# Weights of the modulation and of the first input projection stored in DRAM tile by tile

## The chip, the cores and the metric

The kernel runs on the 8 cores of one Trainium2 chip, one program on all of them with different data. The metric is the device time in microseconds of the slowest core; lower is better.

## The reference, cut to what matters

Two layers of a hybrid backbone are applied to four latent sequences of 1024 tokens (cores 0 to 3) and to sixteen prompts of 256 tokens (four prompts on each of cores 4 to 7). `D_MODEL` is 1024, `DEPTH` is 2.

```python
def _layer(x, mod, lp, ctx):
    sh1, sc1, g1, sh2, sc2, g2 = jnp.split(mod, N_MOD, axis=-1)
    y, cache = _mixers(x * (1 + sc1) + sh1, lp, ctx)
    x = _layer_norm(ALPHA * x + g1 * y, lp['ln1_g'], lp['ln1_b'])
    f = _conv_ffn(x * (1 + sc2) + sh2, lp)
    x = _layer_norm(ALPHA * x + g2 * f, lp['ln2_g'], lp['ln2_b'])
    return x, cache

# in _mixers: one projection for attention, RG-LRU and the convolution branch
proj = h @ lp['w_in']
q, k, v, xb, xc = jnp.split(proj, IN_SPLITS, axis=-1)

# in reference, for each layer l
mod_ctx = (jax.nn.silu(c_ctx) @ w_mod[l] + b_mod[l])[None, None, :]
mod_lat = (jax.nn.silu(c) @ w_mod[l] + b_mod[l])[:, None, :]
```

`w_mod` is (2, 1024, 6144) and `w_in` is (2, 1024, 2304), in float32. The change concerns how these two are stored; what is computed stays.

## The kernel before, in words

Activations are held transposed, features on the 128 partitions and 1024 tokens along the free dimension: `xT` in float32 and `hT` (the modulated input) in bf16, both as 8 blocks `kc` of 128 features. TensorE multiplies weight blocks of 128x128 (bf16) by 128x512 pieces of `hT`; `th` is the half of the tokens.

**Weights** come in tiles of a fixed order, the list of `weight_tiles()`. A tile is `kc` blocks of 128 rows by `ncols` columns, most often 8 by 512. Four slots of the buffer `wsl` are used in turn (tile i in slot i % 4). All loads into `wsl` are DMAs that GpSimd (POOL) issues, and they turn float32 in DRAM into bf16 in SBUF; so a tile that the profile lists with 1024 KB is 2048 KB in DRAM. Before a load GpSimd waits until TensorE has finished with the tile that held the slot (`w_end`), and TensorE waits in `pe_weights` for the tile to land. The names are: `("mod", l, j)`, twelve tiles of `w_mod` a layer; `("win", l, j)`, five tiles of the input projection, whose columns are sorted on the host into `w_in_ext`; then `fa`, `mb`, `out`, `up` and `dn` for the rest.

**Where a tile lies in DRAM** is set by `weight_source`. Tiles with an offset lie in one flat tensor `wts`, written on the host as (partition, k, column): one run per partition, 16 KB of float32 for an 8x512 tile. The 24 `mod` tiles and the five `("win", 0, j)` tiles have no offset. They are cut out of `w_mod` and `w_in_ext` in their matrix layout, where one row of a tile is 2 KB (1 KB for the tile with 256 columns) and lies 24 KB, or 9 KB, from the next row; a tile is 1024 such runs.

**The opening** is `pe_program` up to the first projection. SyncE issues first `ident`, `vecs`, then `cond`, `flag`, `h0`, `stk` (each a small table with 128 rows), then the eight 512 KB blocks `x0` to `x7` of the input. GpSimd issues `mod` tiles 0 to 3, the tables `ropec` and `ropes` (256 KB each in bf16), then `("win", 0, 0)` when TensorE is done with `mod` tile 0, `("win", 0, 1)` when it is done with tile 1, `maskb` and `lruw`, and `("win", 0, 2)` after `mod` tile 2. TensorE's order is written out by hand:

```python
FIRST = ("x0", "m0", "x1", "x2", "x3", "x4", "x5", "x6", "m1", "x7", "m2", "m3")
```

`x` is the transposition of a block of the input (8 transposes, L138), `m` the 32 matmuls of a `mod` tile with `scond` (L135, one column each). ScalarE and VectorE copy the transposes out of PSUM into `xT`. After `m3` VectorE adds the bias and forms `der` (L144, L147), then ScalarE and VectorE write `hT` (L141, L147), and the 160 matmuls of the projection follow (`pe_attn_in`, `ps<-sb_hT,sb_wsl`), 64 of them on tile `("win", 0, 0)`. GpSimd's and SyncE's next work waits for the last block of `hT`.

**Later** the `mod` tiles 4 to 11 of each layer are used in small pieces between the attention's tiles (`pe_attn`), with one slot coming free about every 9 us, while SyncE stores `nk`, `nv` and `xT` (to `xk`). The four `mod` tiles for layer 1 are loaded and used around layer 0's down projection.

The profile shows two DMA queues: q0 (software_dynamic) carries what GpSimd issues, q1 (hardware_dynamic) what SyncE issues. It counts packets, which are called records here, since each is one run as written into SBUF: 1 KB for a tile of `w_mod` (1024 records), 8 KB for an 8x512 tile of `wts` (128 records), 4 KB for a block of the input (128 records).

Of the kernel before, what the change touches and what calls it, by code (L numbers as in the profile page):

```python
# [12 lines left out]
D = 1024  # L13
T = 1024
DEPTH = 2
# [16 lines left out]
for _n, _w in [("bmod", 48), ("lcw", 16), ("lcb", 4), ("lba", 8), ("lbx", 8), ("llam", 8), ("cw", 128),  # L32
# [5 lines left out]

WIN_CHUNKS = ["kA", "v", "q0", "q1", "q2", "q3", "xb0", "xb1", "xb2", "xb3",
              "a0", "g0", "a1", "g1", "a2", "g2", "a3", "g3"]  # L40
NWIN = len(WIN_CHUNKS) * 128
WIN_TILES = [(0, 512), (512, 256), (768, 512), (1280, 512), (1792, 512)]
SWAP16 = list(range(16, 32)) + list(range(16))

# [14 lines left out]
def weight_tiles():  # L59


    names = []
    for l in range(DEPTH):
        if l == 0:
            names += [(("mod", 0, j), 8, 512) for j in range(4)]
        names += [(("win", l, j), 8, WIN_TILES[j][1]) for j in range(3)]
        names += [(("mod", l, j), 8, 512) for j in range(4, 12)]
        names += [(("win", l, 3), 8, 512), (("fa", l, 0), 24, 128), (("fa", l, 1), 24, 128)]
        names += [(("win", l, 4), 8, 512), (("fa", l, 2), 24, 128), (("fa", l, 3), 24, 128)]
        names += [(("mb", l, n), 24, 128) for n in range(8)]  # L70
        names += [(("out", l, j), 8, 512) for j in range(2)]
        names += [(("up", l, j), 8, 512) for j in range(11)]
        if l + 1 < DEPTH:
            names += [(("mod", l + 1, j), 8, 512) for j in range(4)]
        names += [(("dn", l, n), NFF, 128) for n in range(4, 8)]
    tiles, off = [], 0
    for name, kc, ncols in names:
        own = name[0] != "mod" and name[:2] != ("win", 0)
        tiles.append((name, kc, ncols, off if own else None))
        off += 128 * kc * ncols if own else 0  # L80
    return tiles


WEIGHT_ELEMS = sum(128 * kc * ncols for _, kc, ncols, off in weight_tiles() if off is not None)
DN_OFF = {}
for _l in range(DEPTH):
    for _n in range(4):
        DN_OFF[(_l, _n)] = WEIGHT_ELEMS
        WEIGHT_ELEMS += 128 * NFF * 128

# [113 lines left out]
def build_program():  # L204
# [3 lines left out]
    def din(name, shape, dt=F32):  # L208
        return nc.dram_tensor(name, list(shape), dt, kind="ExternalInput").ap()
# [17 lines left out]
    stk_d = din("stk", [128, 32])  # L227
    vecs_d = din("vecs", [DEPTH, 128, NV])
    lruw_d = din("lruw", [DEPTH, 128, 16, 128])
    wmod_d = din("w_mod", [DEPTH, D, 6 * D])  # L230
    win_d = din("w_in_ext", [DEPTH, D, NWIN])
    wts_d = din("wts", [WEIGHT_ELEMS])

    y_d = dout("y", [T, D])
# [148 lines left out]


    wtiles = weight_tiles()
    wpos = {tile[0]: i for i, tile in enumerate(wtiles)}

# [1 line left out]
        return wsl[:, s, 0:kc * ncols].rearrange("p (k n) -> p k n", k=kc)  # L389

    def weight_source(kind, l, j, kc, ncols, off):
        if kind == "mod":
            return wmod_d[l, :, j * 512:(j + 1) * 512].rearrange("(k p) n -> p k n", p=128)
        if off is None:
            c0 = WIN_TILES[j][0]
            return win_d[0, :, c0:c0 + ncols].rearrange("(k p) n -> p k n", p=128)
        return wts_d[off:off + 128 * kc * ncols].rearrange("(p k n) -> p k n", p=128, k=kc)

    w_end = {}
# [8 lines left out]
    def sig(name, step=1):  # L408
        sigs.append(Sig(es.enter_context(nc.semaphore(name)), step))
        return sigs[-1]  # L410
# [3 lines left out]
    w_in = [sig("w_in%d" % i, 16) for i in range(NSLOT)]  # L414
# [1142 lines left out]
    def pool_weights(pool, upto):  # L1557
        while pool.tile <= min(upto, len(wtiles) - 1):
            i = pool.tile
            if i >= NSLOT:  # L1560
                pool.wait_ge(grp, w_end.get(i - NSLOT))
            (kind, l, j), kc, ncols, off = wtiles[i]
            pool.dma_start(slot_view(i % NSLOT, kc, ncols), weight_source(kind, l, j, kc, ncols, off)).then_inc(w_in[i % NSLOT], i)
            pool.tile = i + 1
# [44 lines left out]
    def pool_program(pool):  # L1609
# [10 lines left out]
        for l in range(DEPTH):  # L1620
# [43 lines left out]
            for c in range(NFF):  # L1664
                if c % 2 == 0:
                    pool_use(pool, ("up", l, c // 2))
                if c % 4 == 2 and c < 16:
                    pool.wait_ge(by_dve, ("P", l, 15, 2))
                    pool.dma_start(dnw[:, c // 4, :, :], weight_source("dn", l, c // 4, NFF, 128, DN_OFF[(l, c // 4)])).then_inc(dnw_in, (l, c // 4))
                pool.wait_ge(gelu_ok, (l, c))  # L1670
                pool.wait_ge(by_dve, ("up", l, c, 1))
                pool.tensor_tensor(gTc(c), vt[:, c % 2, :], gl[:, c % 2, :], ALU.mult).then_inc(gate_ok, (l, c))
# [127 lines left out]
def _weight_tile(mats, w_in_ext, name):  # L1800

    kind, l, j = name
    if kind in ("fa", "mb"):
        mg = mats["w_merge"][l].reshape(8, 128, 3, D).transpose(1, 2, 0, 3)
        br = mats["w_branch"][l].reshape(3, 4, 128, D).transpose(2, 0, 1, 3)
        parts = [(2 * j, 0), (2 * j + 1, 0)] if kind == "fa" else [(j, 1), (j, 2)]
        return np.concatenate([w[:, b, :, n * 128:(n + 1) * 128] for n, b in parts for w in (mg, br)], axis=1)
    if kind == "up":
        m = mats["ffn_w_up"][l].reshape(8, 128, 2, DFF)
        return m.transpose(1, 0, 2, 3)[:, :, :, j * 256:(j + 1) * 256]  # L1810
    if kind == "win":
        c0, nc_ = WIN_TILES[j]
        m = w_in_ext[l][:, c0:c0 + nc_]
    elif kind == "dn":
        m = mats["ffn_w_down"][l][:, j * 128:(j + 1) * 128]
    else:
        m = mats["w_out"][l][:, j * 512:(j + 1) * 512]
    return m.reshape(-1, 128, m.shape[1]).transpose(1, 0, 2)


def _prep_shared(inp):
    sh = {}
    w_in = np.asarray(inp["w_in"], np.float32)
    cols = []
    qc = lambda h: np.arange(h * 64, (h + 1) * 64)
    kc = lambda g: 512 + np.arange(g * 64, (g + 1) * 64)
# [15 lines left out]
            c = int(name[1])  # L1842
            cols.append(1280 + 512 + c * 128 + np.arange(128))
    cols = np.concatenate(cols)
    sh["w_in_ext"] = np.ascontiguousarray(w_in[:, :, cols])
    vec = np.zeros((DEPTH, 128, NV), np.float32)
    f = lambda a: np.asarray(a, np.float32)
    for l in range(DEPTH):
# [33 lines left out]
    sh["lruw"] = lw  # L1882
    sh["ident"] = np.eye(128, dtype=np.float32)
    sh["stk"] = np.tile(0.5 * np.eye(32, dtype=np.float32), (4, 1))
    sh["w_mod"] = np.ascontiguousarray(f(inp["w_mod"]))
    mats = {k: f(inp[k]) for k in ("w_branch", "w_merge", "w_out", "ffn_w_up", "ffn_w_down")}
    wts = np.empty(WEIGHT_ELEMS, np.float32)
    for name, kc, ncols, off in weight_tiles() + [(("dn",) + ln, NFF, 128, off) for ln, off in DN_OFF.items()]:
        if off is not None:
            wts[off:off + 128 * kc * ncols] = _weight_tile(mats, sh["w_in_ext"], name).ravel()  # L1890
    sh["wts"] = wts
    return sh


def make_in_maps(inp):
    sh = _prep_shared(inp)
    xs = np.asarray(inp["x_sample"], np.float32)
    xp = np.asarray(inp["x_prompt"], np.float32)
# [66 lines left out]
```

## Time and profile before

| | us |
|---|---|
| median of 2 runs | 1311.08 (1310.96 to 1311.19) |
| the profiled execution | 1309.4 |
| its span, slowest core (core 0) | 1307.7 |
| spans of the 8 cores | 1303.5 to 1307.7 |
| TensorE (PE) busy, core 0 | 1166.9 |
| the first matmul of the projection begins, core 0 | 59.78 |
| GpSimd's busy time, core 0 | 254.5 |

The profile is of core 0; its span runs from its first to its last instruction. 1.7 us of the profiled execution lie outside it. All times in the sections below count from the start of the span. The chip's DMA read 203.22 MB of DRAM for this core over the span, and wrote 14.71 MB.

### The profile page before, as it was taken

Reading aid. Unit: us, or ns where it says so; the run is one execution under the profiler, and the core shown is the slowest. Engines: PE = TensorE matmul, PEld = TensorE weight load, DVE = VectorE, ACT = ScalarE, POOL = GpSimd, SP = SyncE. Lnnn points to the kernel's source line nnn. Section 1 sums busy time; section 2 is a strip of 40 time slices with the busy share of each in tenths; the row PEclk is TensorE's granted clock in tenths of the full one; section 3 lists DMA queues with packets and bytes.
Section 4 is the critical chain, followed back from the end, with each engine's and each line's share of the span. In section 5 each row is a group of like instructions: output and inputs, shape, how many; then the busy total and the mean of one; then the engine's idle time right before and its main releaser. Section 6 shows DMA issues by size and latency. Waiting matters only on the chain.

```text
span 1307.7 us, 18992 instructions; the slowest of 8 cores (1303.5 to 1307.7 us)
## 1 busy us (share of the span) xinstructions
PE 1166.9 (89%) x6546; PEld 531.8 (41%) x6546; DVE 826.9 (63%) x1155; ACT 666.9 (51%) x782; POOL 254.5 (19%) x271
## 2 busy tenths in 40 slices
PE   3398969989998999999997997998999899999994
PEld 3143424434443344444443333443444334444443
DVE  1283775766656887771359686775654788776154
ACT  2127857766235665451242885775623566544144
POOL 1311010100003133342115001010001223333110
PEclk9598989989999999999999898999999899999997
DMA  9999932560782165557057992345097325553003
GB/s 209 159 144 226 154 57 46 105 134 8 155 179 53 34 116 112 95 90 121 1 97 101 249 161 47 78 95 118 1 197 158 64 32 110 103 93 67 1 1 129
DMA packets 66892, 134.00 MB, mean 102 GB/s; under 512 B 11568, under 2 KB 46960, under 8 KB 62960
## 3 DMA queue, kind: packets, MB, share of 16 engines
q0 software_dynamic: 45328, 94.51, 44.5%
q1 hardware_dynamic: 21472, 38.28, 10.1%
q8 instruction: 55, 0.90, 0.3%
q14 instruction: 37, 0.30, 0.1%
HBM read 203.22 MB, written 14.71 MB: 167 GB/s over the span
## 4 chain that ended last, share of the span: by engine, by line
PE 74%; DVE 11%; issue 6%; DMA 4%; ACT 4%; POOL 0%; DVEq 0%; ACTq 0%; POOLq 0%
PE ps L135 74%; DVE sb_xT L144 3%; DMA sb_wsl<-w_in_ext 3%; DVE sb_arena L144 2%; ACT sb_arena L141 2%; DMA sb_wsl<-w_mod 1%; DVE sb_arena L156 1%; DVE sb_arena L162 1%; ACT L141 1%; PE ps L138 1%; DVE sb_arena L150 1%; DVE sb_xT L150 1%; DVE sb_arena L159 1%; POOL sb_arena L144 0%; DVE sb_arena L147 0%
## 5 line engine op out<-in xcount | busy, mean ns | idle before, releaser
L135 PE MATMUL ps<-sb_hT,sb_wsl 128*128 128x512 bf16 x2752 | 624.2, 385 | 23.4 <-DMA sb_wsl<-w_in_ext 9.7
L135 PEld LDWEIGHTS ps<-sb_hT,sb_wsl 128*128 128x128 bf16 x2752 | 271.1, 99 | 362.6 <-issue 51.5
L150 DVE SCALAR_TENSOR_TENSOR sb_arena<-ps,sb_vecs,sb_arena 128x1020 f32<-128x1020 f32 x176 | 220.3, 1273 | 50.2 <-ACT sb_arena L141 50.0
L141 ACT ACTIVATE sb_arena<-ps,sb_vecs 128x1024 f32<-128x1024 f32 x104 | 123.5, 1189 | 160.4 <-PE ps L135 78.7
L135 PE MATMUL ps<-sb_arena 128*128 128x512 bf16 (+7 forms) x608 | 122.9, 345 | 13.4 <-DVE sb_arena L156 8.9
L150 DVE SCALAR_TENSOR_TENSOR sb_xT<-ps,sb_der,sb_xT 128x512 f32<-128x512 f32 x64 | 47.7, 748 | 132.4 <-PE ps L135 132.3
L141 ACT ACTIVATE sb_arena<-ps,sb_hbm 128x512 f32<-128x512 f32 x96 | 65.6, 687 | 116.8 <-PE ps L135 97.3
L141 ACT ACTIVATE sb_arena<-ps 128x512 f32<-128x512 f32 (+4 forms) x140 | 87.6, 644 | 56.6 <-PE ps L135 48.3
L141 ACT ACTIVATE sb_arena<-sb_xT 128x512 bf16<-128x512 f32 x64 | 40.3, 630 | 142.7 <-DVE sb_xT L150 132.3
L168 POOL DMA_DIRECT2D sb_wsl<-wts x63 | 35.3, 561 | 398.3 <-PE ps L135 393.1
L144 DVE TENSOR_TENSOR sb_xT<-sb_xT,sb_arena 128x512 f32<-128x512 f32 x160 | 106.3, 716 | 3.7 <-DVE sb_arena L150 0.5
L141 ACT ACTIVATE sb_arena<-sb_arena 128x1024 bf16<-128x1024 f32 (+2 forms) x88 | 84.5, 972 | 12.1 <-DVE sb_arena L147 6.1
L150 DVE SCALAR_TENSOR_TENSOR sb_arena<-sb_arena,ps 128x512 f32<-128x512 f32 x64 | 43.9, 685 | 68.2 <-PE ps L135 67.0
L141 ACT ACTIVATE sb_arena<-ps,sb_ctxb 128x1024 bf16<-128x1024 f32 x64 | 71.3, 1114 | 24.7 <-PE ps L135 24.4
L144 POOL TENSOR_TENSOR sb_arena<-sb_xT 128x512 bf16<-128x512 f32 x32 | 43.8, 1369 | 162.2 <-DVE sb_xT L150 153.7
L135 PEld LDWEIGHTS ps<-sb_arena 128*128 128x128 bf16 (+1 forms) x608 | 37.7, 95 | 81.0 <-issue 74.4
L135 PE MATMUL ps<-sb_arena,sb_wsl 128*128 128x512 bf16 x288 | 69.3, 379 | 0.0
L144 DVE TENSOR_TENSOR sb_arena<-sb_arena 128x1024 f32<-128x1024 f32 (+2 forms) x60 | 58.0, 976 | 14.6 <-ACT sb_arena L141 12.4
L135 PE MATMUL ps<-sb_arena,sb_onesb 128*128 128x512 bf16 x128 | 42.2, 395 | 22.9 <-ACT sb_arena L141 9.4
L162 DVE RECIPROCAL sb_arena<-sb_arena 128x512 f32<-128x512 f32 x16 | 53.6, 3353 | 0.5
L147 DVE TENSOR_SCALAR sb_arena<-ps,sb_esink 64x512 f32<-64x512 f32 x32 | 24.0, 750 | 46.6 <-PE ps L135 45.8
L135 PE MATMUL ps<-sb_confT,sb_wsl 128*128 128x512 bf16 x192 | 49.2, 384 | 4.3 <-ACT sb_confT L141 4.3
(115 smaller groups left out, 1289.1 us busy)
## 6 DMA issues: line engine op xcount, KB each, us to landing
sb_wsl<-wts POOLq DMA_DIRECT2D x30, 1024.0 KB, 9.5
sb_wsl<-w_mod POOLq DMA_DIRECT2D x24, 1024.0 KB, 19.6
sb_wsl<-wts POOLq DMA_DIRECT2D x24, 768.0 KB, 10.7
sb_upad<-sb_confT SPq DMA_DIRECT2D x128, 71.3 KB, 2.4
xk<-sb_xT SPq DMA_DIRECT2D x16, 512.0 KB, 17.5
sb_xT<-xk SPq DMA_DIRECT2D x16, 512.0 KB, 12.6
sb_arena<-wts POOLq DMA_DIRECT2D x8, 704.0 KB, 12.3
sb_wsl<-wts POOLq DMA_DIRECT2D x8, 704.0 KB, 7.9
```

The costliest lines, as they stand in the source:

```text
L135: return Ins(self.e and self.e.matmul(out, lhsT, rhs, start=start, stop=stop))
L138: return Ins(self.e and self.e.transpose(out=out, in_=in_, identity=identity))
L141: return Ins(self.e and self.e.activation(out=out, in_=in_, func=func, **kw))
L144: return Ins(self.e and self.e.tensor_tensor(out=out, in0=in0, in1=in1, op=op))
L147: return Ins(self.e and self.e.tensor_scalar(out=out, in0=in0, scalar1=scalar1, scalar2=scalar2, op0=op0, op1=op1))
L150: return Ins(self.e and self.e.scalar_tensor_tensor(out=out, in0=in0, scalar=scalar, in1=in1, op0=op0, op1=op1))
L156: return Ins(self.e and self.e.tensor_copy(out=out, in_=in_))
L159: return Ins(self.e and self.e.stream_shuffle(out=out, in_=in_, mask=mask))
L162: return Ins(self.e and self.e.reciprocal(out=out, in_=in_))
L168: return Ins(self.e and self.e.dma_start(out=out, in_=in_))
```

## The change

`w_mod` and `w_in_ext` are no longer inputs of the kernel. Every tile gets an offset in `wts`, which the host fills in the same layout (partition, k, column) as the others. Order, slots, waits, tile shapes and the number of DMAs stay: GpSimd's DMAs of these 29 tiles now read one run per partition (128 runs of 16 KB; 8 KB for the tile with 256 columns) in place of 1024 runs of 2 KB (or 1 KB). No instruction moves on any engine.

```diff
@@ weight_tiles
-        own = name[0] != "mod" and name[:2] != ("win", 0)
-        tiles.append((name, kc, ncols, off if own else None))
-        off += 128 * kc * ncols if own else 0
+        tiles.append((name, kc, ncols, off))
+        off += 128 * kc * ncols
@@ build_program
-    wmod_d = din("w_mod", [DEPTH, D, 6 * D])
-    win_d = din("w_in_ext", [DEPTH, D, NWIN])
     wts_d = din("wts", [WEIGHT_ELEMS])
@@ weight_source
-        if kind == "mod":
-            return wmod_d[l, :, j * 512:(j + 1) * 512].rearrange("(k p) n -> p k n", p=128)
-        if off is None:
-            c0 = WIN_TILES[j][0]
-            return win_d[0, :, c0:c0 + ncols].rearrange("(k p) n -> p k n", p=128)
         return wts_d[off:off + 128 * kc * ncols].rearrange("(p k n) -> p k n", p=128, k=kc)
@@ _weight_tile, on the host
+    elif kind == "mod":
+        m = mats["w_mod"][l][:, j * 512:(j + 1) * 512]
```

## Rows read from the trace of the kernel before

**Rows 1.** Busy share of TensorE, and DMA over the span in 40 slices.
```profile
PE 1166.9 (89%) x6546; PEld 531.8 (41%) x6546; DVE 826.9 (63%) x1155; ACT 666.9 (51%) x782; POOL 254.5 (19%) x271
...
DMA  9999932560782165557057992345097325553003
```

**Rows 2.** Chain that ended last, in order of time: start us, us, what.
```profile
1.55 19.61 DMA sb_wsl<-w_mod
...
22.96 36.47 DMA sb_wsl<-w_in_ext
59.78 37.32 PE ps L135 x160
```

**Rows 3.** Waits, whole run: engine, line, what; total us, times, longest.
```profile
PE ps L135 <- DMA sb_wsl<-w_mod: 15.1, 4, 5.2
...
PE ps L135 <- DMA sb_wsl<-w_in_ext: 9.7, 1, 9.7
```

**Rows 4.** Timeline of TensorE, opening: start, us, work, [idle before <-releaser].
```profile
16.96 1.94 PE L138 MATMUL ps<-sb_ident,sb_arena 128*128 128x128 f32 x8 [16.96 <-DMA sb_arena<-x]
...
31.71 1.07 PE L138 MATMUL ps<-sb_ident,sb_arena 128*128 128x128 f32 x8 [1.46 <-DMA sb_arena<-x]
35.39 0.99 PE L135 MATMUL ps<-sb_scond,sb_wsl 128*128 128x1 bf16 x32 [2.61 <-DMA sb_wsl<-w_mod]
36.24 1.95 PE L138 MATMUL ps<-sb_ident,sb_arena 128*128 128x128 f32 x8
...
49.14 0.99 PE L135 MATMUL ps<-sb_scond,sb_wsl 128*128 128x1 bf16 x32 [5.16 <-DMA sb_wsl<-w_mod]
59.78 0.58 PE L135 MATMUL ps<-sb_hT,sb_wsl 128*128 128x512 bf16 x1 [9.65 <-DMA sb_wsl<-w_in_ext]
```

**Rows 5.** DMA queues, us 4 to 10: packets, MB, share of 16 engines.
```profile
q0 software_dynamic: 466, 0.48, 58.1%
q1 hardware_dynamic: 594, 0.40, 27.7%
```

**Rows 6.** DMA queues, us 10 to 30.
```profile
q1 hardware_dynamic: 1267, 3.93, 59.2%
q0 software_dynamic: 1276, 1.29, 48.0%
```

**Rows 7.** DMA queues, us 338 to 356.
```profile
q0 software_dynamic: 400, 2.16, 74.3%
q1 hardware_dynamic: 394, 1.48, 26.9%
```

**Rows 8.** DMA queue q0, us 34 to 42.
```profile
q0 software_dynamic: 1135, 1.14, 112.6%
```

**Rows 9.** DMA of us 552 to 561, one tile alone.
```profile
q0 software_dynamic: 1040, 1.05, 76.1%
...
sb_wsl<-w_mod POOLq DMA_DIRECT2D x1, 1024.0 KB, 8.3
```

**Rows 10.** DMA of us 469 to 478, one tile alone.
```profile
q0 software_dynamic: 144, 1.05, 63.3%
...
sb_wsl<-wts POOLq DMA_DIRECT2D x1, 1024.0 KB, 8.2
```

**Rows 11.** Issues into wsl by GpSimd: ns min/median/max, first and last start.
```profile
L168 POOL DMA_DIRECT2D sb_wsl<-wts x63: 531/555/606, 155.6 to 1203.8; - x63
L168 POOL DMA_DIRECT2D sb_wsl<-w_mod x24: 876/884/1057, 1.6 to 754.6; - x24
```

**Rows 12.** Writes of hT, us 50 to 62: ns min/median/max, first and last start.
```profile
L147 DVE TENSOR_SCALAR sb_hT<-sb_xT,sb_der,sb_modT x10: 537/540/546, 50.9 to 55.0; 128x512 bf16<-128x512 f32 x10
```

**Rows 13.** Busy us by stretch; the third last column is the granted clock.
```profile
25.00:29.00 4.00, 3.53 (x21) 3.29 (x19) 1.75 (x4) 1.79 (x3) 0.00 (x0) 1.00 1.09 270
...
61.00:63.00 2.00, 2.00 (x6) 0.73 (x5) 0.00 (x0) 0.00 (x0) 2.00 (x7) 0.50 1.11 169
...
65.00:67.00 2.00, 2.00 (x11) 0.86 (x10) 1.88 (x4) 0.60 (x1) 2.00 (x4) 0.97 1.07 172
```

## What the change should do

> **What bounds the kernel now.** I read the busy shares first. TensorE is busy for 89% of the span [rows 1], so a change of loads can only act where TensorE waits for one. Then the waits: of TensorE's waits for weights, four are for `w_mod`, 15.1 us together, and one for `w_in_ext`, 9.7 us [rows 3], and nothing later in the run has a wait for these tensors. All five lie in the opening, as the timeline shows: `m1` ends a wait of 2.61 us at 35.39, `m3` one of 5.16 at 49.14, and the projection one of 9.65 at 59.78 [rows 4]. The chain of waits agrees: a `w_mod` load to 21.2, then the `w_in_ext` load issued at 22.96 and 36.47 us under way, then the projection [rows 2]. A tile alone lands in 8.3 us [rows 9], so most of those 36 us is queueing. DMA is the bound of the first 60 us: its slices there are at 9 of 10 [rows 1]. So what the other 24 of the 29 tiles cost can change without moving the end (TensorE was not waiting, and they only get shorter), and the change is worth what it does to the first matmul of the projection, now at 59.78.
>
> **What a tile costs.** Share of the 16 engines times the stretch: a `w_mod` tile alone takes 76.1% of 9 us, 6.85 us [rows 9]; a `wts` tile of the same size alone takes 63.3%, 5.70 us [rows 10]. With the queue full, 1135 records pass in 8 us, that is 7.2 us for the 1024 of one tile [rows 8]. For `wts` tiles with a second queue active, 2.16 MB took 74.3% of 18 us, 13.4 us, or 6.5 us for a tile of 1.05 MB [rows 7]. So the gain of a tile lies between 0.7 us (7.2 less 6.5) and 1.5 (7.2 less 5.7). Five tiles stand ahead of the first projection matmul: four `mod` tiles and `("win", 0, 0)`, 3.5 to 7.5 us of DMA time.
>
> The Trainium skill's page HBM Reference (Specifications (TRN2)) gives a core about 358 GB/s when both cores of a pair read. Single tiles read here at 2.10 MB in 6.85 us, 306 GB/s, and 2.10 in 5.70, 368 GB/s [rows 9, 10]: the trace agrees that the long runs are near such a limit and the short ones below it. As an estimate from that page, the 16.2 MB ahead of the projection (five tiles of 2.10 MB, the input 4.19, rope tables 1.05, `vecs` 0.48) would be read in 45 us, where they now take about 54.
>
> **GpSimd's issues.** An issue from `w_mod` takes 884 ns, one from `wts` 555 [rows 11]: 29 times 0.33 is 9.5 us less on GpSimd. GpSimd is mostly waiting for TensorE when it issues; only the first tile counts, up to 0.3 us earlier. Its four issues in the up projection of layer 0 stand between its multiplications, while TensorE is never idle. Worth 0 to 0.3 us.
>
> **Who waits after that: the input.** This is the step that changes the sum. The two queues are served record by record in turn: in us 10 to 30, 1276 records of q0 and 1267 of q1 [rows 6]; in 338 to 356, with records of 4 to 6 KB in q0, 400 and 394 [rows 7]; in 4 to 10, 466 and 594 [rows 5]. Today a record of the input (4 KB) waits behind one of 1 KB. After the change it waits behind one of 8 KB. q1's list is the longer in records: per engine 8 each for `cond`, `flag`, `h0` and `stk`, then 64 for the input; q0 has only 32 for the four `mod` tiles and 16 for the rope tables. So the `mod` tiles come early and the input late; today it is the reverse (input done by 36, `mod` tile 3 at 49).
>
> I work this out per engine. A long record costs 0.71 us alone (5.70/8) and 0.81 beside input records (6.5/8). An input record costs 59.2% of 20 us over 3.93 MB, 3.0 us a MB, 1.6 us a block of 0.52 MB, 0.20 us a record [rows 6]; alone I take 0.185, as the shares there sum to 107%. A small record costs about 0.05. Both queues start by 5.5 us, with some 28 small records left.
> - 28 long records beside 28 small: 28 x 0.76 = 21.3, to 26.8.
> - 4 long beside 4 of the input: 4 x 1.01 = 4.0, to 30.8. All `mod` tiles are there.
> - 16 of the rope tables beside 16 of the input: 16 x 0.40 = 6.4, to 37.2. `x0` is complete at 32.4.
> - `x0` and `m0` take 1.94 and 0.99 [rows 4], then issue and start of `("win", 0, 0)` some 2.2 (0.6 to issue, the rest the start of its data, my value): it flows from 37.9. In between 3.5 records of the input.
> - its 8 records beside 8 of the input: 8.1, to 46.0. It is no longer last.
> - the remaining 32.5 records of the input at 0.185: 6.0, to 52.0. `x7` lands.
>
> Behind `x7` stand on TensorE: the end of `x6` and `m1`, then `x7`, `m2`, `m3`. Eight transposes take 1.95 or 1.07 us, by clock [rows 4], an `m` 0.99. That is 3.4 to 5.3 us. From the end of `m3` (50.13) to the first written block of `hT` (50.9 plus 0.54) [rows 4, 12] are 1.3. So 4.7 to 6.6 behind `x7`; I take 6.4, since the transposes arrive faster than the slow ones are done. First matmul at 58.4. It then runs beside the writing of `hT` (0.54 us a block on VectorE [rows 12]), where today all of `hT` is written 4 us ahead: 0.5 us more.
>
> **The clock** gives something back. Today the projection starts at half clock (granted 0.50 at 61 to 63, 0.97 at 65 to 67 [rows 13]) after an almost idle TensorE; six matmuls in 2.0 us there, where eleven fit at 65 to 67 [rows 13]. About 12 run so, near 0.43 us instead of 0.21: 2.6 us. After the change TensorE is busy with `x4` to `x7` and the `m`s right ahead; it was busy for 3.53 of 4 us at 25 to 29, with the clock granted in full [rows 13]. I take these 2.6 us. Sum: 59.8 less (58.4 + 0.5 - 2.6) is 3.5 us.
>
> **After the first matmul** nothing new should be late. `("win", 0, 1)` and `("win", 0, 2)` are issued after `m1` and `m2`, near 54 and 57, beside an idle q1, and are used 14 and 21 us into the projection. GpSimd and SyncE go on at the last block of `hT`, 55.5 today; then about 61 (5 us behind its start). Their loads for the attention (`cv`, `ck`, `mod` tile 4) are needed 35 us after that. If one of them were late by then it would cost some us; I take zero.
>
> **Sum.** The profiled execution, 1309.4 (1307.7 and 1.7 outside), becomes 1305.9; its distance to the median, 1.7 us, stays: 1311.1 - 3.5 = 1307.6, say 1307.5. Ends: all 40 long records at 0.71 give 1.2 us more; all at 0.81, 2.8 less; a full clock for the transposes too 1.7 more, no clock gain 2.6 less (0.5 of it back, since slow matmuls hide the writing of `hT`). Alone or together: 1304.5 to 1312.5.
>
> **Rivals.**
> 1. *The weights stay last.* If a turn between the queues is by bytes and not by record, the input comes as early as today and `("win", 0, 0)` is what the projection waits for; it lands 3.5 to 7.5 us earlier and `m3` is done well ahead. That gives 1303.5 to 1307.5. For it speaks only that records are perhaps not turns; against it the counts 1276 to 1267 where the sizes are 1 and 3 KB on average [rows 6]. The Trainium skill's page DMA: Bandwidth & Descriptors (Queues, rings and completion order) says that an engine goes round its queues packet by packet, and that a packet is typically 9 to 17 descriptors. If small descriptors were so grouped, q0 would pass many 1 KB records a turn; the counts in the trace are one to one, which does not bear that grouping out here. Chance 0.15.
> 2. *The input is starved: slower.* Place: `x7`, paced by the 40 long records per engine. If one costs more than 0.81 when all eight cores read long runs at once, every 0.05 us moves `x7` by 2. My 3.5 us are used up at about 0.81 in place of 0.71 for the first 28 (2.8 us) and a little more; without the clock's gain at 0.74. At 0.95 for all 40, `x7` lands near 60 and the kernel takes 1316. For it: the 28 small records of q1, each waiting behind 8 KB, and reads at 322 GB/s in 338 to 356 (5.8 MB in 18 us), no faster than in 10 to 30 [rows 6, 7]. Against: single tiles do read faster [rows 9, 10]. Chance 0.2.
> 3. *Nothing moves*: the saved DMA time is just eaten by the tail behind `x7`, within 1 us, 1310 to 1312. Or the layout brings nothing when the queue is full. Chance 0.2.
>
> The forecast, 1304.5 to 1310, has 0.45. The range 1301.5 to 1312 leaves out most of rival 2. A measurement of this kernel can tell about 2% (26 us) from no change by the bound of the chances; no case comes near: faster 0.005, same 0.99, slower 0.005.
>
> **What would show it.** In the changed profile: `x0`'s transposes at about 32 in place of 16.96, and the waits of TensorE named after the input, not `wsl`; `m1` to `m3` without waits; first projection matmul near 58 with full clock; q0's record count down by 29 x 896, about 26,000; issues of 0.55 us throughout; from 100 us on everything shifted by one constant. It would be wrong if `x0` still came at 17 (rival 1), or if the shift at 60 us were not found at the end.

## The result: slower by about 4.7 us

The changed kernel takes 1315.56 us (median of 12 runs; the kernel before on the same chip: 1310.23, 11 runs). The ratio is 1.0036, with a 95% interval of 1.0026 to 1.0046, so 4.7 us more (3.4 to 6.0). The ratios here leave out some disturbed executions that the medians still hold, so I work out microseconds from the ratios, times 1310. The forecast was 3.5 us less, and its range ended at 1312: it was wrong. What came has the mechanism of rival 2, an input that is starved by the long records beside it.

The page of the changed kernel (core 5, the slowest, span 1312.8; the profiled execution took 1314.66): busy times of the engines, the DMA share in 40 slices, and the queue of GpSimd's DMAs.

```profile
PE 1167.7 (89%) x6546; PEld 531.7 (40%) x6546; DVE 827.1 (63%) x1155; ACT 666.8 (51%) x782; POOL 246.8 (19%) x271
...
DMA  9899931561782266547057992345097315543003
...
q0 software_dynamic: 19344, 94.51, 42.5%
```

TensorE does the same work in the same time, and the DMA slices are nearly those of before, full in the opening [rows 1]. GpSimd's issues are shorter, as all DMAs of weights together show (core 0; duration min/median/max in ns, first and last start):

```profile
L166 POOL DMA_DIRECT2D sb_wsl<-wts x92: 531/538/694, 1.5 to 1207.5; - x92
```

So neither the matmuls nor the issues became heavier [rows 11]. What changed is who waits for what, and the chain of waits says it (core 5; start, us, what):

```profile
16.07 38.14 DMA sb_arena<-x
...
63.85 8.13 PE ps L133 x30
```

The chain ran over `w_mod` and `w_in_ext` [rows 2]; now it runs over the input `x`, to 54.21. TensorE's waits on core 0 (total us, times, longest) agree; a wait for `wsl` no longer appears [rows 3]:

```profile
PE ps L136 <- DMA sb_arena<-x: 45.2, 4, 37.5
```

TensorE's timeline in the opening of core 0 (L136 is now the transposes, L133 the matmuls) is the answer to [rows 4]:

```profile
37.55 1.94 PE L136 MATMUL ps<-sb_ident,sb_arena 128*128 128x128 f32 x8 [37.55 <-DMA sb_arena<-x]
39.28 1.04 PE L133 MATMUL ps<-sb_scond,sb_wsl 128*128 128x1 bf16 x32
40.77 5.69 PE L136 MATMUL ps<-sb_ident,sb_arena 128*128 128x128 f32 x32 [0.46 <-DMA sb_arena<-x]
49.94 1.06 PE L136 MATMUL ps<-sb_ident,sb_arena 128*128 128x128 f32 x8 [3.48 <-DMA sb_arena<-x]
54.73 1.94 PE L136 MATMUL ps<-sb_ident,sb_arena 128*128 128x128 f32 x8 [3.73 <-DMA sb_arena<-x]
56.47 1.04 PE L133 MATMUL ps<-sb_scond,sb_wsl 128*128 128x1 bf16 x32
57.37 1.95 PE L136 MATMUL ps<-sb_ident,sb_arena 128*128 128x128 f32 x8
59.11 1.89 PE L133 MATMUL ps<-sb_scond,sb_wsl 128*128 128x1 bf16 x64
62.72 7.53 PE L133 MATMUL ps<-sb_hT,sb_wsl 128*128 128x512 bf16 x19 [1.72 <-ACT sb_hT L139]
```

`x0` came at 37.55 in place of 16.96. The four `mod` tiles are all there by then (`m0` follows without a wait). `x5` and `x6` come after waits of 3.48 and 3.73 us (at 49.94 and 54.73), and behind `x6` the whole tail (`m1`, `x7`, `m2`, `m3`, `hT`) is still to do. `x7` lands while TensorE is busy with `x6` and `m1`, so nothing waits for it. The projection starts at 62.72 in place of 59.78.

Over the eight cores this start was 57.29 to 59.78 before (mean 58.2, core 0 the latest) and is 61.04 to 64.29 now (mean 62.6): 4.4 us later. From there to the last matmul the mean went from 1242.1 to 1242.8. So nearly all of the 4.7 us is made before the first projection matmul. In the table below, **start** is this mean over the eight cores.

How the input became late stands in the DMA queues (core 0; packets, MB, share of 16 engines). First us 10 to 30:

```profile
q0 software_dynamic: 438, 3.20, 98.8%
q1 hardware_dynamic: 438, 0.02, 2.9%
```

The 3.20 MB are 390 records of 8 KB; the other 48 of q0 are under 512 bytes. (A share over 100%, as below, means that the times of an engine's records overlap.) Then 29 to 31:

```profile
q0 software_dynamic: 39, 0.32, 101.4%
q1 hardware_dynamic: 39, 0.00, 3.2%
```

31 to 33:

```profile
q0 software_dynamic: 57, 0.24, 83.3%
q1 hardware_dynamic: 60, 0.03, 7.6%
```

and 39 to 41:

```profile
q1 hardware_dynamic: 188, 0.70, 98.8%
```

Before, q1 moved 3.93 MB in 10 to 30 [rows 6]; now 0.02. The counts are still one to one, also in two microseconds (39 and 39): a turn is one record. But nearly all of q0's records are 8 KB, and what stands in q1 ahead of the input are records of 128 bytes and less, each of which waits for one of 8 KB. The landing times of SyncE's issues say it directly (us 0 to 62; KB each, median us from issue to landing), after:

```profile
sb_arena<-x SPq DMA_DIRECT2D x8, 512.0 KB, 35.7
...
sb_stk<-stk SPq DMA_DIRECT2D x1, 16.0 KB, 30.6
```

and before:

```profile
sb_arena<-x SPq DMA_DIRECT2D x8, 512.0 KB, 17.7
...
sb_stk<-stk SPq DMA_DIRECT2D x1, 16.0 KB, 10.6
```

`stk`, a table of 16 KB issued just ahead of the input, took 30.6 us to arrive.

### The profile page after: what moved, and what is told of

Same layout as the page of the kernel before. It is cut to its first block, busy times and chain, and to the rows that moved or that the text cites. A ratio compares the mean times of both kernels' runs of the same rounds, so it can differ in the third digit from the quotient of the medians.

```text
span 1312.8 us, 18992 instructions; the slowest of 8 cores (1308.2 to 1312.8 us)
## 1 busy us (share of the span) xinstructions
PE 1167.7 (89%) x6546; PEld 531.7 (40%) x6546; DVE 827.1 (63%) x1155; ACT 666.8 (51%) x782; POOL 246.8 (19%) x271
## 3 DMA queue, kind: packets, MB, share of 16 engines
q0 software_dynamic: 19344, 94.51, 42.5%
## 4 chain that ended last, share of the span: by engine, by line
PE 72%; DVE 12%; issue 6%; ACT 3%; DMA 3%; SPq 2%; POOL 0%; DVEq 0%; ACTq 0%; POOLq 0%
PE ps L133 71%; DVE sb_arena L142 3%; DVE sb_xT L142 3%; DMA sb_arena<-x 3%; SPq L166 2%; ACT sb_arena L139 2%; DVE sb_arena L157 1%; DVE sb_arena L154 1%; DVE sb_arena L160 1%; PE ps L136 1%; DVE sb_arena L148 1%; ACT L139 1%; DVE sb_xT L148 1%; ACT sb_hT L139 0%; POOL sb_arena L142 0%
## 5 line engine op out<-in xcount | busy, mean ns | idle before, releaser
L133 PE MATMUL ps<-sb_hT,sb_wsl 128*128 128x512 bf16 x2752 | 623.8, 384 | 16.1 <-ACT sb_hT L139 6.3
L133 PEld LDWEIGHTS ps<-sb_hT,sb_wsl 128*128 128x128 bf16 x2752 | 270.7, 99 | 355.7 <-issue 44.3
L166 POOL DMA_DIRECT2D sb_wsl<-wts x92 | 51.0, 556 | 570.2 <-PE ps L133 544.0
L133 PE MATMUL ps<-sb_arena 128*128 128x512 bf16 (+7 forms) x608 | 123.1, 345 | 13.9 <-DVE sb_arena L154 8.9
L133 PEld LDWEIGHTS ps<-sb_arena 128*128 128x128 bf16 (+1 forms) x608 | 37.9, 96 | 81.7 <-issue 75.1
L133 PE MATMUL ps<-sb_arena,sb_wsl 128*128 128x512 bf16 x288 | 69.3, 379 | 0.0
L142 DVE TENSOR_TENSOR sb_arena<-sb_arena 128x1024 f32<-128x1024 f32 (+2 forms) x60 | 58.3, 980 | 14.6 <-ACT sb_arena L139 12.4
L133 PE MATMUL ps<-sb_arena,sb_onesb 128*128 128x512 bf16 x128 | 42.6, 398 | 22.7 <-ACT sb_arena L139 9.2
L136 PE MATMUL ps<-sb_ident,sb_arena 128*128 128x128 f32 x112 | 18.8, 331 | 47.5 <-DMA sb_arena<-x 45.1
```

The source lines that it names most:

```text
L133: return Ins(self.e and self.e.matmul(out, lhsT, rhs, start=start, stop=stop))
L136: return Ins(self.e and self.e.transpose(out=out, in_=in_, identity=identity))
L142: return Ins(self.e and self.e.tensor_tensor(out=out, in0=in0, in1=in1, op=op))
L166: return Ins(self.e and self.e.dma_start(out=out, in_=in_))
```

## The experiments

Each was timed beside the kernel before. All edits are made to the changed kernel unless said otherwise. Most of them stay within 4 us of the kernel before, so two of them are told apart only where their intervals, about 0.001 (1.3 us) to either side, leave room.

| | ratio to before [95%] | us by the ratio | start, mean |
|---|---|---|---|
| before | 1 | 0 | 58.2 |
| changed kernel | 1.0036 [1.0026, 1.0046] | +4.7 | 62.6 |
| rows inside the tile (e1) | 1.0027 [1.0016, 1.0038] | +3.5 | 62.5 |
| only `mod` long (e2) | 0.9996 [0.9986, 1.0007] | -0.5 | 58.3 |
| only `win` long (e3) | 1.0028 [1.0017, 1.0039] | +3.7 | 61.4 |
| `mod` tiles held back (e4) | 1.0006 [0.9997, 1.0015] | +0.8 | 59.2 |
| `m1` to `m3` early (e5) | 1.0036 [1.0023, 1.0049] | +4.7 | 61.0 |
| `h0`, `stk` behind the input (e6) | 1.0027 [1.0016, 1.0038] | +3.5 | 61.8 |
| 2 KB records (e7) | 0.9999 [0.9991, 1.0008] | -0.1 | 57.7 |
| 4 KB records (e8) | 1.0028 [1.0017, 1.0039] | +3.7 | 61.6 |
| before, rope tables late (e9) | 0.9976 [0.9966, 0.9985] | -3.1 | 55.9 |
| rope tables late (e10) | 1.0013 [1.0004, 1.0022] | +1.7 | 59.6 |
| 2 KB records, rope late (e11) | 0.9976 [0.9963, 0.9988] | -3.1 | 54.8 |
| one queue, rope late (e12) | 0.9960 [0.9947, 0.9973] | -5.2 | 53.3 |
| before, one queue, rope late (e13) | 0.9980 [0.9970, 0.9989] | -2.6 | 55.5 |
| one queue (e14) | 0.9982 [0.9972, 0.9991] | -2.4 | 57.5 |

### Which part of the layout: e1, e2, e3, e7, e8

One helper sets in how many runs `h` a partition of a tile is stored; with 8 a tile is again 1024 records of 1 KB, but inside its own 2 MB of `wts`.

```diff
+def pieces(kind, l):
+    return 8 if (kind == "mod" or (kind == "win" and l == 0)) else 1
-        return wts_d[off:off + 128 * kc * ncols].rearrange("(p k n) -> p k n", p=128, k=kc)
+        h = pieces(kind, l)
+        src = wts_d[off:off + 128 * kc * ncols]
+        if h > 1:
+            return src.rearrange("(h p m) -> p h m", h=h, p=128)
+        return src.rearrange("(p k n) -> p k n", p=128, k=kc)
...
+            dst = wsl[:, i % NSLOT, 0:kc * ncols].rearrange("p (h m) -> p h m", h=h)
```

**e1**, all 29 tiles with 8 runs a partition.

> The 29 tiles lie in the flat tensor, each tile in one piece, but inside a tile row by row (k, partition, column), so a tile is again 1024 runs of 2 KB and goes as 1024 records of 1 KB. Theory A (the two queues take turns record by record, and long records starve the input): equal to the kernel before, 1309 to 1311, input block 0 transposed at 16 to 18 us. Theory B (what costs is where the weights lie in DRAM, not how long a record is): equal to the changed kernel, near 1315, and the first transposes near 37 us.

Measured: 1313.88 (before 1309.99). The order of arrival went back as expected, but the time didn't. Queues in us 10 to 30, core 0:

```profile
q1 hardware_dynamic: 1186, 3.69, 57.9%
q0 software_dynamic: 1186, 1.20, 47.8%
```

and TensorE's opening:

```profile
16.67 1.94 PE L142 MATMUL ps<-sb_ident,sb_arena 128*128 128x128 f32 x8 [16.67 <-DMA sb_arena<-x]
...
53.01 0.99 PE L139 MATMUL ps<-sb_scond,sb_wsl 128*128 128x1 bf16 x32 [6.61 <-DMA sb_wsl<-wts]
63.26 3.14 PE L139 MATMUL ps<-sb_hT,sb_wsl 128*128 128x512 bf16 x7 [9.25 <-DMA sb_wsl<-wts]
```

The input is early (16.67) and the weights last, as in the kernel before [rows 4]. But in 10 to 30 only 1186 records passed in each queue in place of 1276 and 1267 [rows 6], 7% less, and `m3`'s tile came at 53.01 in place of 49.14. Both theories missed: the order was that of theory A, the time nearly that of theory B. Records of the same size passed more slowly in these 20 us when the 2 KB rows of a tile lie side by side in DRAM than when they lie 24 KB apart (9 KB for a `win` tile). In us 36 to 46, with q0 alone, core 0 passed 1451 records here and 1473 before, a difference of 1.5%, so it is no fixed price of a record either. I found no cause for it.

**e2**, `mod` tiles long, only the `win` tiles of layer 0 with 8 runs (`return 8 if kind == "win" and l == 0 else 1`).

> The 24 modulation tiles as in the change (records of 8 KB), the five input projection tiles of layer 0 row by row inside the tile (1024 records each). Theory A: the loss comes with the four modulation tiles that run beside the input; the first projection tile, with short records, lets the input pass better, so 1313 to 1315 and the first transposes near 37 us as in the changed kernel. Theory C (the loss comes from the projection tiles, being late or slow): near 1310.

Measured: 1311.19, level with before by the ratio. Theory A had put `x0` late, which came, but the time at 1313 to 1315; the time is that of theory C, by which the projection tiles make the loss. `x0` came even later than in the changed kernel, as TensorE's timeline of core 0 shows, and yet the projection began 3 us earlier:

```profile
40.01 1.94 PE L142 MATMUL ps<-sb_ident,sb_arena 128*128 128x128 f32 x8 [40.01 <-DMA sb_arena<-x]
...
52.25 1.07 PE L142 MATMUL ps<-sb_ident,sb_arena 128*128 128x128 f32 x8 [1.95 <-DMA sb_arena<-x]
...
59.69 6.54 PE L139 MATMUL ps<-sb_hT,sb_wsl 128*128 128x512 bf16 x18 [1.73 <-ACT sb_hT L145]
```

So the 32 long records an engine of the `mod` tiles, which make `x0` late, do not make the loss by themselves. The last blocks do: with short records of `("win", 0, 0)` beside them the last wait for the input ended at 52.25, with long ones at 54.73. From there to the projection it is 7.4 us in e2 and 8.0 in the changed kernel.

**e3**, `mod` tiles with 8 runs, `win` long (`return 8 if kind == "mod" else 1`).

> The reverse: modulation tiles row by row inside the tile (1024 records), the input projection tiles of layer 0 with 8 KB records. Theory A: the input is as early as in the kernel before, and the first projection tile, the last that is waited for, takes about 1 us less: 1308.5 to 1310. Theory C: near 1315.

Measured: 1314.44. The forecast of a gain missed. The number is near theory C's, but `x0` is early (14.40 on core 0) and the projection waits for the weights, as in e1, whose slow layout for `mod` this kernel shares. It is level with e1, and does not tell what long `win` tiles do by themselves.

**e7** and **e8** put the size between: `h` = 4 (records of 2 KB) and `h` = 2 (4 KB) for all 29 tiles.

```diff
-    return 8 if (kind == "mod" or (kind == "win" and l == 0)) else 1
+    return 4 if (kind == "mod" or (kind == "win" and l == 0)) else 1   # e7; 2 in e8
```

> The 29 tiles stored in four pieces (piece, partition, elements), so records of 2 KB (4 KB in DRAM). Theory A/E: the input passes at 2 KB a turn and is done near 40 us, the weights are last again, as in the kernel before, so the tail is the short one; the time is 1308 to 1311. If any departure from the matrix layout costs 3 to 5 us (as row by row inside the tile did), 1313 to 1315.

> The same with two pieces: records of 4 KB, as long as those of the input. Theory A/E: both queues are done at about the same time, near 54 us, input block 7 a little before or after the first projection tile, with part of the long tail: 1310 to 1314, between the 2 KB and the 8 KB records.

Measured: 1309.25 and 1313.36 (before 1309.35), both as expected. Queues in us 10 to 30, core 0, with 2 KB records:

```profile
q0 software_dynamic: 960, 1.90, 66.3%
q1 hardware_dynamic: 968, 2.50, 39.5%
```

with 4 KB records:

```profile
q0 software_dynamic: 696, 2.66, 81.8%
q1 hardware_dynamic: 702, 0.99, 18.1%
```

Turns stay one to one at each of these sizes, and what q1 moved in these 20 us fell with the neighbour's record: 3.93 MB beside 1 KB [rows 6], 2.50 beside 2 KB, 0.99 beside 4 KB, 0.02 beside 8 KB. With 2 KB the projection still waits for the weights; with 4 KB it waits for `hT`, that is for the input ahead of it. TensorE on core 0, 2 KB:

```profile
58.80 7.39 PE L139 MATMUL ps<-sb_hT,sb_wsl 128*128 128x512 bf16 x24 [9.57 <-DMA sb_wsl<-wts]
```

and 4 KB:

```profile
62.53 3.83 PE L139 MATMUL ps<-sb_hT,sb_wsl 128*128 128x512 bf16 x8 [2.43 <-ACT sb_hT L145]
```

### What stands ahead of the input: e4, e5, e6

**e4** lets the input go first: GpSimd waits for the sixth block before it issues the four `mod` tiles and all that follows.

```diff
+        pool.wait_ge(xin_in[5], 0)
         pool_weights(pool, NSLOT - 1)
```

> The change, and GpSimd waits until input block 5 has landed before it issues the first modulation tile, so that the input has the DMA engines to itself. Theory A: the input lands by about 19 us; then the five weight tiles at about 6.2 us each and the rope tables (3.2 us) follow without a second queue, and the first projection matmul starts at 53 to 56 us instead of 62.4: 1303.5 to 1307. Theory D (the opening costs what its bytes cost at a fixed rate, whatever the order): the hold leaves engines idle for some us and the end is no earlier than in the changed kernel, 1315 or more.

Measured: 1311.43. Between the two: better than the changed kernel by 3.9 us, but not the gain of theory A. TensorE's opening, core 0:

```profile
10.96 1.94 PE L136 MATMUL ps<-sb_ident,sb_arena 128*128 128x128 f32 x8 [10.96 <-DMA sb_arena<-x]
30.91 0.99 PE L133 MATMUL ps<-sb_scond,sb_wsl 128*128 128x1 bf16 x32 [18.01 <-DMA sb_wsl<-wts]
...
60.37 5.83 PE L133 MATMUL ps<-sb_hT,sb_wsl 128*128 128x512 bf16 x18 [9.01 <-DMA sb_wsl<-wts]
```

The input is all there early, and the weights follow one at a time. In us 14 to 22 only q1 moved anything, 2.15 MB. In 20 to 24 the two queues together kept core 0's engines busy for 48% of the time (35.8% and 11.9%), so 2 us went idle at the handover. That this idle time is what keeps e4 from theory A's gain is argued, not shown; e14 below, without such a gap, starts the projection 1.7 us earlier on the mean.

**e5** puts all four `m` right behind `x0`, so that less stands behind `x7`. GpSimd waits for the seventh block before it loads `("win", 0, 1)`, so that this tile stays behind the input.

```diff
-FIRST = ("x0", "m0", "x1", "x2", "x3", "x4", "x5", "x6", "m1", "x7", "m2", "m3")
+FIRST = ("x0", "m0", "m1", "m2", "m3", "x1", "x2", "x3", "x4", "x5", "x6", "x7")
...
+        pool.wait_ge(xin_in[6], 0)
```

> The change, with the four modulation steps of TensorE moved ahead of input blocks 1 to 7 (their weights have landed long before), and the second projection tile held until input block 6 has landed, so that it does not run beside the input. Theory E (the DMA engines finish the opening's transfers when they did before, but now the input is last, and behind its last block stand 7 us of TensorE, ScalarE and VectorE work where behind the last weight tile stood 2): three us of that work (m1, m2, m3) leave the tail, the first projection matmul comes at 59 to 60 and the time is 1311 to 1313. If the tail is not what costs: 1315.

Measured: 1314.26 (before 1309.35). Forecast were a start at 59 to 60 and 1311 to 1313; both missed. The projection starts 1.6 us earlier on the mean (61.0), but the rest of the run took 1244.5 in place of 1242.8, so the gain is gone. Why the rest is longer stays open: on core 0 TensorE has no wait for a `win` tile there.

**e6** moves the issues of `h0` and `stk` behind those of the input: 16 small records an engine fewer ahead of `x0`.

```diff
-        sp.dma_start(h0t[:], h0_d).then_inc(ld["h0"], 0)
-        sp.dma_start(stk[:], stk_d).then_inc(ld["stk"], 0)
...
+        sp.dma_start(h0t[:], h0_d).then_inc(ld["h0"], 0)      # behind the loop over x
+        sp.dma_start(stk[:], stk_d).then_inc(ld["stk"], 0)
```

> The change, with the two small tables h0 and stk (8 records per engine each) issued behind the input and not ahead of it. Theory A/E: each small record takes a turn against one 8 KB record, so 16 turns of about 0.82 us less stand ahead of the input: the first transposes at 24 to 27 us in place of 37. The sum of the DMA work is the same and the input is still last: block 7 ends within 1 us of the changed kernel's, and the time stays at 1314 to 1316. If instead the starving of the first blocks cost the time, it would fall by several us, to 1310 or less.

Measured: 1312.68, 1.2 us better than the changed kernel by the ratio, within the intervals of both. In us 10 to 30 of core 0 q1 now moved 0.55 MB, and `x0` was transposed at 30.87 in place of 37.55, a gain of 6.7 us for the first block, where 10 to 13 were expected (and a time of 1314 to 1316). The last one landed no earlier (54.7 to 56.7 over the cores, 54.1 to 57.3 in the changed kernel). The small tables decide when `x0` comes, not when `x7` does. This is what e2 said too.

### Bytes ahead of the last transfer: e9, e10, e11

Both lists together hold what the projection waits for and 1 MB that it doesn't, the rope tables. These edits issue them behind `("win", 0, 0)`; e9 on the kernel before, e10 on the changed one, e11 on e7.

```diff
-        pool_use(pool, ("mod", 0, 0))
+        pool_use(pool, ("mod", 0, 1))
...                                        # the DMAs of ropec and ropes
-        pool_use(pool, ("mod", 0, 1))
```

> The kernel before (matrix layout) with one edit: the two rope tables are issued behind the first projection tile, not ahead of it. Theory E (what counts is the last transfer of the opening and the work behind it): here the weights are last, so the projection tile lands 3 us (the 16 records of the tables per engine) earlier: first projection matmul about 55, time 1306 to 1307.5. If the opening is bound by something else than the queue, 1309 to 1310.

> The same edit in the changed kernel. Theory E: the input is last there, and the rope tables still take their turns ahead of its last blocks, so block 7 lands when it did and nothing is won: 1314 to 1316. If bytes ahead of the first projection matmul are all that counts, 3 us less: 1311 to 1312.5.

> The 29 tiles in four pieces (records of 2 KB) with the rope tables late. Theory E: weights last as in the kernel before and slightly faster (block 7 of the input ends at 42, the projection tile at about 52): 1305.5 to 1307.5, at least as good as the matrix layout with the same edit.

Measured: 1307.17, 1311.31 and 1306.19 (before 1310.04). The same edit gave 3.1 us on the kernel before and 3.0 on the changed one (1.0036 to 1.0013). For e10 I had expected no change, since the tables' records are short: that missed, and the other theory's bound held. The queues in us 33 to 43 of e10, core 0:

```profile
q1 hardware_dynamic: 872, 3.17, 94.5%
q0 software_dynamic: 16, 0.13, 8.5%
```

With no tables between, the input flows almost alone, 3.17 MB in 10 us. In whatever turns it is served, what counts for the last transfer is all that both queues move ahead of it. With 2 KB records the weights were last as in the kernel before, and the gain was the same (e11).

### One queue: e12, e13, e14

If turns are the cause, one queue has none. The eight loads of the input go to GpSimd's queue, ahead of the weights; e14 does only this, e12 also the late tables, e13 both on the kernel before.

```diff
+        for tb in range(8):
+            pool.dma_start(XIN[tb], x_d[tb * 128:(tb + 1) * 128, :]).then_inc(xin_in[tb], 0)
         pool_weights(pool, NSLOT - 1)
...
-        for tb in range(8):
-            sp.dma_start(XIN[tb], x_d[tb * 128:(tb + 1) * 128, :]).then_inc(xin_in[tb], 0)
```

> The changed kernel's layout with the input's eight blocks issued by GpSimd on its own queue, ahead of the modulation tiles, and the rope tables late: no turns between input and weights are left, so the long records can starve nobody. Theory E: the input ends at 19 to 21 us, the projection tile at 52 to 54, with the short tail: 1306 to 1309. If long records are slow in themselves when all cores read, 1311 or more.

> The kernel before (matrix layout) with the two edits of the one-queue version: the input issued by GpSimd ahead of the modulation tiles, the rope tables behind the first projection tile. If the long runs save 0.7 to 0.9 us a tile where all cores read: five tiles, 3.5 to 4.5 us more than with the long runs, 1307.5 to 1309 (the long runs gave 1304.2). If the layout saves nothing in the opening: 1304 to 1305.

> The changed kernel with one edit, the input issued by GpSimd ahead of the modulation tiles; the rope tables where they were. Nothing takes turns with the long records, the last transfer is the projection tile with its short tail. Against the changed kernel (1315) this removes the starving and the long tail; against the one-queue version with late rope tables (1304.2) it carries 3 us of tables: 1306.5 to 1308. If the turns are not what costs, 1312 or more.

Measured: 1304.19, 1307.11, 1307.45; e14 fell in its range, e12 and e13 came 1.8 and 0.4 us below theirs. e14 differs from the changed kernel only in the queue of the input and takes 7.1 us less (1.0036 to 0.9982). The one edit does two things, though: it takes the turns away, and it puts the input ahead of the weights. e4, which put the input first and kept two queues, gave 3.9 of them.

The late tables give four kernels that differ in the layout and the queue alone. With short runs the move to one queue brought nothing (e9 to e13, 0.9976 to 0.9980), with long runs 6.9 us (e10 to e12, 1.0013 to 0.9960). So it is not that one queue is better as such: it takes away what the long records cost in two. The projection of e14 waits for weights again, on core 0:

```profile
57.51 8.87 PE L133 MATMUL ps<-sb_hT,sb_wsl 128*128 128x512 bf16 x28 [9.03 <-DMA sb_wsl<-wts]
```

e12 against e13 prices the long runs by themselves, with nothing to starve. Queue q0 in us 22 to 42, core 0, long runs:

```profile
q0 software_dynamic: 459, 3.37, 101.4%
```

short runs:

```profile
q0 software_dynamic: 3082, 3.11, 113.4%
```

20 us for 3.37 MB are 6.2 us a tile of 1.05 MB, and for 3.11 MB 6.7. The times: 0.9960 to 0.9980, 2.6 us, for five tiles. The two intervals just overlap; the five runs of e12 took 1303.99 to 1305.18, the fastest of e13 1305.82, and e12's projection starts 2.2 us earlier on the mean. TensorE's opening in e12, core 0:

```profile
9.74 1.94 PE L136 MATMUL ps<-sb_ident,sb_arena 128*128 128x128 f32 x8 [9.74 <-DMA sb_arena<-x]
...
53.14 13.17 PE L133 MATMUL ps<-sb_hT,sb_wsl 128*128 128x512 bf16 x52 [6.33 <-DMA sb_wsl<-wts]
```

In e13 this matmul began at 54.66.

e12 beats both kernels, by 5.2 us (3.5 to 6.9) against the one before. It reads 2 x 3.37 MB in 20 us, 337 GB/s. The Trainium skill's page HBM Reference (Specifications (TRN2)) gives about 358 GB/s for a core when both of a pair read. The long runs get within 6% of that, the short ones (311 GB/s) within 13%. As an estimate from that page's figure, a further layout has some 6% of the tile time left to gain.

## Why the prediction was wrong

**What bounds the kernel, and where the change acts: right.** Only the opening moved. The 24 other tiles became cheaper to issue and to load (q0's records fell from 45328 to 19344, by 29 x 896 = 25984) and gained nothing: on core 0 the two kernels differ by 2.9 us at the first projection matmul and by 3.7 at the last matmul.

**The saving of a tile: below the range.** 0.7 to 1.5 us each was forecast. In one queue the five gave 2.6 us, 0.5 each (e12 against e13). The price alone [rows 10] did not hold in the full queue: 6.2 us against 5.70.

**Turns by record: right.** Counts of 438 to 438 (8 KB beside 128 bytes), 696 to 702, 960 to 968 and 1186 to 1186: at no size of record did q0 and q1 differ by more than 1%. The Trainium skill's page DMA: Bandwidth & Descriptors (Queues, rings and completion order) lets an engine drain a packet of typically 9 to 17 descriptors in a turn. Equal counts over 20 us alone do not exclude that, as both queues could be grouped alike; but in us 20 to 21 of core 0 each of the 22 small records of q1 starts 3 to 5 ns ahead of a long one of q0, so here the trace does not agree with the grouping. Rival 1, by which the weights stay last, is refuted: the order of arrival did turn over.

**The schedule of the two lists: the step that failed.** It let the input start at 26.8 with 28 long records out, and have `x7` there at 52.0. In the trace of core 0:
- A pair of a long and a small record cost 0.76 in the sum. In 10 to 30 it was 16 engines x 20 us / 390 long records = 0.82, and in 29 to 31 the same (16 x 2 / 39). The sum had taken the price of a tile alone, 0.71 [rows 10], for the first 28. The long records ended near 32 in place of 30.8.
- I had 28 small records left to pair when the turns began. In us 29 to 31 q1 still moved 0.00 MB, and 0.03 in 31 to 33: practically all 32 long records were paired with small ones, so the input had none of the four turns beside them that I gave it. Its start moved from 26.8 to about 32, and `x0` from 32.4 to 37.4. For the end this counts less: four records of the input at 0.2 were still to do, 0.8 us. With the 1.2 above, the queues were 2.0 us behind the sum.
- The input alone took what I had put: 0.70 MB in 39 to 41 are 171 records of 4 KB, 0.187 us each over 16 engines, against 0.185.
- `x6`, which TensorE waits for, landed at 54.49, and `x7`, issued at 20.55, at 55.7: 3.7 us later than the sum had it. Where the other 1.7 arose I can't say. The chain, and the landing of the last block of the input:

```profile
15.64 38.85 DMA sb_arena<-x
```

```profile
sb_arena<-x SPq DMA_DIRECT2D x1, 512.0 KB, 35.2
```

The queues in 54 to 60 agree, 55 more records and then none:

```profile
q1 hardware_dynamic: 55, 0.17, 6.9%
```

Before, `("win", 0, 0)` landed at 59.43 (22.96 + 36.47 [rows 2]). So the last transfer that the projection needs landed 3.7 us earlier, where the sum had 7.4.

**The tail behind `x7`: sized a little too low.** From 55.7 to 62.72 are 7.0 us, where 6.4 were forecast. Before, the landing of the last transfer was followed by the first matmul within 0.35 us, since everything else was done. This exchange was in the sum in kind: the last transfers now have `m1`, `x7`, `m2`, `m3` and `hT` behind them. It takes 6.6 us more, and a transfer that lands 3.7 us earlier doesn't pay for it: 2.9 us lost on core 0. Over the eight cores the last landing went from 57.8 to 55.5 on the mean and the time from there to the first matmul from 0.4 to 7.1 us, which is the 4.4.

**The clock: the other term that failed.** I took 2.6 us for a TensorE kept busy by the late transposes. The windows of core 0 (us, busy of PE, PEld, DVE, ACT, POOL, granted clock, DMA share, GB/s) answer to [rows 13]:

```profile
47.00:54.00 7.00, 1.06 (x8) 0.86 (x8) 0.95 (x2) 0.60 (x1) 0.00 (x0) 0.84 0.96 201
54.00:57.00 3.00, 2.27 (x27) 2.23 (x28) 0.22 (x1) 0.60 (x1) 0.00 (x0) 0.50 0.17 61
57.00:61.00 4.00, 4.00 (x91) 3.85 (x88) 1.16 (x2) 0.60 (x1) 1.91 (x4) 0.50 0.03 5
...
65.00:67.00 2.00, 2.00 (x6) 0.67 (x5) 1.39 (x4) 1.16 (x3) 0.43 (x1) 0.50 1.02 108
67.00:70.00 3.00, 3.00 (x11) 1.19 (x10) 2.23 (x5) 0.85 (x2) 3.00 (x13) 0.70 1.08 153
```

TensorE was busy for 1.06 of 7 us at 47 to 54, waiting for `x5` and `x6`, and the granted clock fell to 0.50, the 1.2 GHz level, for all of the tail: it makes the tail longer too (transposes at 1.94 us in place of 1.07). About 13 matmuls of the projection ran slow, 12 before, so the 2.6 us did not come. TensorE was busy for all of 57 to 61, and the granted clock was still 0.50 at 65 to 67; I had expected it in full by then.

**Adding up, core 0:** the first matmul was forecast at 58.4 and came at 62.72: 3.7 us from the landing of `x7`, 0.6 from the tail. With the clock's 2.6 that is 6.9 of the 7.1 us between the forecast (3.5 less) and the shift at the 352nd matmul of the run (3.6 more); the 0.5 for writing `hT` beside the projection came as 0.7. The other cores lost more, 3.7 to 5.8 us at the first matmul: core 0 had been the latest before, and a sum made against it alone takes part of the loss away (2.9 on core 0, 4.4 on the mean).

**After the first matmul nothing is late: right**, 0.8 us on the mean.

**The rivals.** Rival 2 came, with its mechanism (the input behind the long records, and small records each waiting behind 8 KB). I gave it 0.2, and the range (to 1312) left most of it out. A long record cost 0.77 (0.82 less the 0.05 that I put on the small one), above the point from which, with no gain from the clock, I had said it decides (0.74). That its time, 1316, is nearly the measured one is in part luck: it stood for 0.95 a record and an `x7` near 60, and `x7` came at 55.7.

Shown by runs: the record's size decides the order and the time (before, e7, e8, after), with e1 as the exception that its place in DRAM counts too; the loss goes when the input leaves the second queue and goes first (e14, one edit, 7.1 us), and the same move brings nothing with short records (e9, e13); the long runs are worth 2.6 us where they starve nothing (e12, e13), so that 2.6 of gain and about 7.3 of loss give the 4.7. Argued only: how the 7.3 divide between the late landing, the tail and the clock, and between the turns and the order. Open: why rows side by side in DRAM are slower (e1), 1.7 us of `x7`'s delay against the sum, and what e5 loses later.

## What to carry to other kernels

Where two DMA queues share the engines record by record, longer records in one take bandwidth from the other, and small tables ahead of a load hold up its first blocks most (6.7 us in e6, and none at its last): before lengthening the runs of a load, list what is in the other queue at that time, and put what is needed first into the same queue ahead of it. Ask of every reordering how much work stands behind the transfer that is then the last: here 0.4 us behind a projection tile, 7.1 behind the input. And move what nobody waits for (here 1 MB of tables, 3 us) behind the last transfer that somebody does.

## What the runs showed of the hardware that was not expected

- Records of the same size and number were slower when a tile's rows of 2 KB followed one another in DRAM than with 24 KB between them: 1186 against about 1270 records a queue in 20 us with both queues at work (core 0), 1451 against 1473 in 10 us of q0 alone, and 3.5 us in the time (e1).
- A record of 8 KB as written (16 KB read) took 0.78 us per engine with q0 alone and full (6.2 us a tile, e12), and 0.82 with a small record between two. A single tile late in the run took 5.70 us, 0.71 a record [rows 10]: the price of a tile alone is no price for the opening. Why is not shown.
- At 10 to 30 us DMA was at 9 of 10 in both kernels, while the profile's count of what they moved fell by nearly 40% (5.22 MB in 10 to 30 before, 3.21 after). That count is of bytes as written. As read, with q0's bytes twice as many in DRAM, it was 6.5 MB before (2 x 1.29 + 3.93) and 6.4 after (2 x 3.20 + 0.02): the engines read as much as before, but weights in place of input. Neither the share nor the bytes say whether what is needed next is among them.
